# The last expert place's rows added to tile 0 from the chip, and tile 0 summed ahead of the overflow loop

## Chip, cores and metric

The kernel runs on one NeuronCore of a Trainium2 chip. The metric is the device time of one execution in microseconds (us), as the median of several. Lower is better.

## What is computed

One sequence of 512 tokens with 1024 features passes through two blocks. The first block is a modulated norm, an attention and state-space mixer, and a mixture of experts. The second block is another mixer (a gated recurrence, a dilated attention and a merge). The change touches the mixture of experts and the start of the second block. Of the reference, what matters is this:

```
logits = (h @ w_router + b_router)            # 512 tokens, 32 experts
top_val, top_idx = top_k(logits, 4); gates = softmax(top_val)
# each token goes through its 4 experts:
gu = x @ w1[e] + b1[e]; gate, up = split(gu)
y  = ((clip(up, -7, 7) + 1) * min(gate, 7) * sigmoid(1.702 * min(gate, 7))) @ w2[e] + b2[e]
moe[token] = sum over its 4 experts of gate * y
x = x + g2 * moe;  x = rmsnorm(x)
# second block
h = rms_norm(x, g_norm) * (1 + scale) + shift
v = h @ w_in_v ; ...
```

## The kernel before

**Places and passes.** The 32 experts are sorted on the chip by how many tokens chose them, and take 32 "places". A place has room for a fixed number of groups of 32 rows (`GROUPS_OF`: 5 groups for place 2, 4 for places 3 to 5, then 3, 2, and 1 group for place 31). `PLACES` (L36) is the order in which places are worked off. A pass handles at most 4 groups, so place 2 takes two passes (one of 4 groups, one of 1 group, with the same weights), and there are `NP` = 33 passes. Rows that find no room in their place would go to an overflow loop of up to 21 blocks of 128 rows. With these inputs none does, so the loop (three turns, each a test that fails) runs no block.

**Weights.** Each place has 12 chunks of 1 MB: 8 for the first product ("up", L931) and 4 for the second ("down", L939). `weight_plan` puts them in one list in the order of first use. SyncE (SP) loads chunk n into slot n mod 17, and waits before that until TensorE (PE) is done with chunk n-17 (`sp.wait_ge(sem("chunks used"), free)`, then the DMA, L470). PE works in this order: up of pass q, turning the rows of pass q+1 (L909), down of pass q-1, turning the hidden values of pass q (L947). A pass of 2 groups issues 16 matrix multiplies per up chunk in the trace, one of 1 group 8.

**Out and back.** The result of a pass is copied from PSUM by ScalarE (ACT, L1472) into `y_sb[q % 2]` and stored to `y_rows` in HBM in four quarters (L352). The last pass splits its quarters between ACT and SP. After the last pass all is gathered back: for each of four tiles of 128 tokens ("tile 0" to "tile 3") and each of the 4 choices, GpSimd (POOL) issues an indirect DMA that brings one row per token into `parts` (L2470, 16 in all, four per tile, on the queue q0). VectorE (DVE) multiplies by the gates and adds (`add_part`, L2171 and L2173).

**Start of the second block.** For each tile PE adds the second bias into PSUM (`second_bias`, L1043) and turns the sum on top of it (`turn_sum`, L1051). DVE adds it to x (`residual`, L2184), ACT squares (L1525), PE sums the squares (`norm_sums`, L1059), ACT takes the root, DVE the reciprocal (L2190), PE spreads it over the partitions (`spread_scale`, L1065), DVE scales (L2196), ACT shifts (L1534), and PE multiplies by the v weights (`v_rows`, L1077, one per half). The v weights are loaded by SP in two halves of 2 MB (`load_v`, L475): half 0 behind the last expert weights, half 1 after tile 0 is gathered. `keep_on(n, bank)` (L613) issues n multiplies whose result nobody reads. Every engine goes through its program in written order:

```
            second_bias(0)
            second_bias(1)
            second_bias(2)
            keep_on(2, 0)
            turn_sum(0)
            keep_on(2, 0)
            norm_sums(0)
            keep_on(2, 0)
            spread_scale(0)
            turn_sum(1)
            v_rows(0, 0)
            norm_sums(1)
            v_rows(0, 1)
```

## Time and profile before

| what | value |
|---|---|
| median of 3 runs | 1970.95 us (1969.44 to 1971.46) |
| the profiled execution's own time | 1973.86 us |
| its span in the trace | 1972.5 us |
| TensorE busy | 1911.1 us, 97% of the span |
| VectorE, ScalarE, GpSimd busy | 805.1, 423.4, 237.4 us |
| HBM traffic over the span | 283 GB/s |

The profiled execution took 1.4 us more than its span and 2.9 us more than the median. Times inside the trace count from the start of the span. The expert stage runs from about 335 to 1318 us, the second block's dense work from about 1347 us to the end. What follows is about 1170 to 1370 us.

### The profile page before, as it was taken

The page shows a single profiled execution, that of the slowest core. Times are in us where ns is not written, and L with a number is a line of the kernel's source. Part 1 is how long each engine was busy: PE and PEld are TensorE (multiplying, and loading weights), DVE is VectorE, ACT ScalarE, POOL GpSimd, SP SyncE. Part 2 cuts the span into 40 slices and gives each one's busy share as a digit, 9 for nine tenths or more (in the row PEclk, how much of TensorE's full clock was granted, in tenths as well). Part 3 has the DMA queues.
Part 4 walks back from the last instruction along what each step waited for, and adds up shares of the span by engine and source line. Part 5 has one row for each costly group of instructions (what it writes and reads, how often), then busy time and mean ns, then how long its engine had stood idle before and what let it go on. Part 6 is the DMA issues. An engine that isn't in the chain of part 4 may idle for free.

```text
span 1972.5 us, 37761 instructions
## 1 busy us (share of the span) xinstructions
PE 1911.1 (97%) x16223; PEld 1062.6 (54%) x16223; DVE 805.1 (41%) x1495; ACT 423.4 (21%) x914; POOL 237.4 (12%) x173
## 2 busy tenths in 40 slices
PE   8999998999999999999999999988999999999998
PEld 4455544343344334333433334335688888888887
DVE  5979875111011111111111011105567677654465
ACT  3323512111011101111101011102234444431102
POOL 0000000000000000000000000012443444360011
PEclk9999999999999999999999999999999999999999
DMA  8375787999999999999999999985121122122221
GB/s 343 121 280 197 283 327 300 420 419 420 420 420 419 421 402 421 419 421 419 421 420 419 420 392 367 420 351 207 65 90 67 69 78 79 67 86 86 86 86 64
DMA packets 103160, 552.85 MB, mean 280 GB/s; under 512 B 14224, under 2 KB 25232, under 8 KB 48208
## 3 DMA queue, kind: packets, MB, share of 16 engines
q1 hardware_dynamic: 81344, 516.84, 64.8%
q10 hardware_dynamic: 14592, 16.77, 2.4%
q0 software_dynamic: 7056, 16.79, 2.3%
q8 instruction: 131, 2.15, 0.4%
q14 instruction: 37, 0.30, 0.0%
HBM read 532.12 MB, written 26.08 MB: 283 GB/s over the span
## 4 chain that ended last, share of the span: by engine, by line
PE 78%; DMA 11%; SPq 5%; DVE 3%; issue 1%; ACT 1%; POOL 0%; ACTq 0%; POOLq 0%; DVEq 0%
PE psum L1118 24%; PE psum L931 23%; PE psum L939 11%; PE psum L600 7%; SPq L470 5%; DMA arena<-in_w 5%; PE psum L1077 3%; DMA work<-in_w 2%; DMA ring<-in_w 1%; DMA arena<-in_mod_slabs 1%; PE psum L924 1%; PE psum L947 1%; PE psum L909 1%; PE psum L1205 1%; PE psum L1224 1%
## 5 line engine op out<-in xcount | busy, mean ns | idle before, releaser
L931 PE MATMUL psum<-arena,ring 128*32 128x512 f32 x3816 | 425.7, 595 | 8.3 <-DMA arena<-in_w 7.6
L931 PEld LDWEIGHTS psum<-arena,ring 128*32 128x32 f32 x3816 | 124.9, 110 | 287.7 <-issue 285.4
L2120 DVE TENSOR_SCALAR h_t<-psum 128x512 f32<-128x512 f32 (+3 forms) x33 | 27.3, 828 | 562.6 <-PE psum L931 562.6
L939 PE MATMUL psum<-arena,h_t 128*32 128x256 f32 x3696 | 212.1, 380 | 6.1 <-DMA arena<-in_w 5.9
L1464 ACT ACTIVATE ring<-psum,mods,gain 128x64 f32<-128x64 f32 (+3 forms) x264 | 85.2, 427 | 598.0 <-PE psum L909 598.0
L1118 PE MATMUL psum<-ring 128*128 128x256 f32 x768 | 171.1, 379 | 0.0
L939 PEld LDWEIGHTS psum<-arena,h_t 128*32 128x32 f32 x3696 | 115.0, 110 | 101.8 <-issue 17.9
L2438 POOL DMA_INDIRECT ring<-h_rows,row_i x33 | 32.8, 995 | 1137.9 <-PE psum L909 830.9
L1118 PEld LDWEIGHTS psum<-ring 128*128 128x128 f32 x768 | 145.8, 190 | 20.1 <-issue 0.3
L1118 PE MATMUL psum<-h_t,ring 128*128 128x256 f32 x672 | 154.3, 379 | 0.3 <-ACT arena L1538 0.3
L1118 PEld LDWEIGHTS psum<-h_t,ring 128*128 128x128 f32 x672 | 126.4, 190 | 23.8 <-issue 7.7
L931 PE MATMUL psum<-ring 128*32 128x512 f32 x1176 | 133.5, 593 | 5.1 <-DMA ring<-in_w 5.1
L1118 PE MATMUL psum<-arena,ring 128*128 128x256 f32 x544 | 119.1, 379 | 0.0
L600 PE MATMUL psum<-h_t,ring 128*128 128x512 f32 x256 | 116.0, 607 | 2.6 <-ACT h_t L1284 2.6
L1118 PEld LDWEIGHTS psum<-arena,ring 128*128 128x128 f32 x544 | 103.3, 190 | 14.2 <-DVE arena L2271 0.2
L2131 DVE COPY h_t<-psum 128x512 f32<-128x512 f32 (+3 forms) x33 | 27.3, 828 | 157.5 <-PE psum L947 157.5
L931 PEld LDWEIGHTS psum<-ring 128*32 128x32 f32 x1176 | 37.7, 110 | 90.8 <-issue 90.8
L600 PEld LDWEIGHTS psum<-h_t,ring 128*128 128x128 f32 x256 | 48.4, 194 | 62.9 <-issue 61.4
L939 PE MATMUL psum<-ring,h_t 128*32 128x256 f32 x1344 | 77.1, 380 | 2.6 <-DMA ring<-in_w 1.8
L1472 ACT ACTIVATE work<-psum 128x512 f32<-128x512 f32 (+3 forms) x33 | 23.3, 707 | 235.0 <-PE psum L939 235.0
L1118 PE MATMUL psum<-work,ring 128*128 128x256 f32 x256 | 60.7, 380 | 1.8 <-DVE work L2271 1.8
L939 PEld LDWEIGHTS psum<-ring,h_t 128*32 128x32 f32 x1344 | 42.0, 110 | 34.9 <-DMA ring<-in_w 3.9
(483 smaller groups left out, 2164.5 us busy)
## 6 DMA issues: line engine op xcount, KB each, us to landing
arena<-in_w SPq DMA_DIRECT2D x272, 1024.0 KB, 27.4
ring<-in_w SPq DMA_DIRECT2D x90, 1024.0 KB, 27.2
ring<-in_pairs SPq DMA_DIRECT2D x40, 1024.0 KB, 4.9
work<-in_w SPq DMA_DIRECT2D x22, 1024.0 KB, 27.4
ring<-in_dot_slabs SPq DMA_DIRECT2D x40, 512.0 KB, 6.0
ring<-in_mod_slabs SPq DMA_DIRECT2D x6, 2048.0 KB, 11.4
ring<-in_proj_slabs SPq DMA_DIRECT2D x24, 512.0 KB, 4.3
y_rows<-arena SPq DMA_DIRECT2D x3, 3584.0 KB, 24.9
```

Of the source, the lines that this page charges most:

```text
L470: sp.dma_start(slot[s], source).then_inc(sem(f"weights {s} loaded"), 16)
L600: mm = pe.matmul(bank, ring[:, n % 4, k, :], src[:, k, :], start=(k == 0), stop=(k == KT - 1))
L909: mm = pe.matmul(psum[:, 4 + k // 4, (k % 4) * tokens:(k % 4 + 1) * tokens], src[rows, k * P:(k + 1) * P], identity[rows, rows], start=Tru ...
L931: mm = pe.matmul(psum[32 * j:32 * j + 32, g, :], x_e[:, c * tokens + g * TG:c * tokens + g * TG + TG], slot[s][:, j * S:(j + 1) * S], star ...
L939: mm = pe.matmul(psum[32 * j:32 * j + 32, 6 + g // 2, (g % 2) * 256:(g % 2) * 256 + 256], h_e[:, g * 256 + half * P + 32 * c:g * 256 + hal ...
L1077: mm = pe.matmul(psum[:, 4 + i, :], h_t[:, k, t * P:(t + 1) * P], ring[:, 4 * i + 4:4 * i + 8, k, :], start=(k == 0), stop=(k == KT - 1))
L1118: mm = pe.matmul(out, stationary[:, k, :], moving[:, k, :], start=(start and k == 0), stop=(k == 3), skip_group_check=True)
L1464: act.activation(x_e[:, k * tokens:(k + 1) * tokens], psum[:, 4 + k // 4, (k % 4) * tokens:(k % 4 + 1) * tokens], ACT.Identity, bias=mods[ ...
L1472: act.activation(dst[:, 0:256 * groups], src[:, 0:256 * groups], ACT.Copy, scale=1.0 / SWISH).then_inc(sem("y kept"), 1)
L2120: dve.tensor_scalar(gate, psum[:, 0:groups, 0:256], LIMIT, None, ALU.min).then_inc(sem("gate clipped"), 1)
L2131: dve.tensor_copy(h_e[:, 0:256 * groups], src[:, 0:256 * groups]).then_inc(sem("h_e kept"), 1)
L2438: pool.indirect_dma_start(out=x_g[n][0:rows, :], out_offset=None, in_=h_rows, in_offset=bass.IndirectOffsetOnAxis(ap=index, axis=0), bound ...
```

## The change

The order of places is changed in two entries: place 26 (2 groups) and place 31 (1 group) trade their positions, so that place 31 comes last and place 26 stands directly behind place 2.

The 32 rows of the last pass no longer reach tile 0 through HBM. Early on, DVE makes a matrix `last_hot` that holds, for each token of tile 0 and each row of the last pass, the gate if the token has that row, else 0; PE turns it, and after the last pass multiplies it with the rows in `y_sb[0]` straight into the PSUM banks of tile 0's bias (`rows_of_last_pass`). In the index list of tile 0's gathers those rows point out of bounds, which leaves them out. The rows are still stored for tiles 1 to 3.

Tile 0's four gathers are issued ahead of the overflow loop. They wait for all passes but the last to be stored and for the last but one weight chunk (`NEAR_END`) to be loaded. DVE sums tile 0 ahead of its loop, and PE turns that sum ahead of its loop. A block of the overflow loop would gather and sum tile 0 once more. The second half of the v weights no longer waits for tile 0's gathers. Behind the loop PE's order and DVE's order are new. The diff, cut to its core:

```diff
-PLACES = [0, 1, 16, 27, 15, 12, 29, 10, 18, 8, 11, 5, 3, 17, 22, 21, 9, 28, 19, 7, 4, 30, 25, 13, 14, 24, 20, 2, 31, 6, 23, 26]
+PLACES = [0, 1, 16, 27, 15, 12, 29, 10, 18, 8, 11, 5, 3, 17, 22, 21, 9, 28, 19, 7, 4, 30, 25, 13, 14, 24, 20, 2, 26, 6, 23, 31]
...
+_near = FOUND[(PASSES[-1][0], 10)]
+NEAR_END = (LOADS[_near][2], sum(load[2] == LOADS[_near][2] for load in LOADS[:_near + 1]))
...
             sp.wait_ge(sem("chunks used"), n_over * CHUNKS + NP * CHUNKS)
             sp.sem_inc(sem("held"), 1)
 
-            sp.wait_ge(sem("first parts 3 gathered"), 16)
             load_v(1)
...
+            def rows_of_last_pass(quarters):
+                for j in quarters:
+                    rows = slice(32 * j, 32 * j + 32)
+                    for half in range(2):
+                        mm = pe.matmul(psum[:, SUM_AT[0] + j // 2, (2 * (j % 2) + half) * P:(2 * (j % 2) + half + 1) * P], y_sb[0][rows, half * P:(half + 1) * P], last_by_row[rows, :],
+                                       start=False, stop=False, skip_group_check=True)
+                mm.then_inc(sem("first sum steps"), 1)
...
             down(NP - 1)
-            keep_on(5, 3)
+            pe.wait_ge(sem("b2 loaded"), 32)
+            second_bias(0)
+            pe.wait_ge(sem("first sum steps"), 1)
+            pe.wait_ge(sem("y kept"), NP)
+            rows_of_last_pass((0, 2))
+            pe.wait_ge(sem("first sum steps"), 2)
+            rows_of_last_pass((1, 3))
+            pe.wait_ge(sem("first sum steps"), 3)
+            pe.wait_ge(sem("parts summed"), 1)
+            turn_first_sum()
...
-            second_bias(0)
             second_bias(1)
+            norm_sums(0)
+            keep_on(5, 0)
+            spread_scale(0)
+            v_rows(0, 0)
+            turn_sum(1)
             second_bias(2)
-            keep_on(2, 0)
-            turn_sum(0)
-            keep_on(2, 0)
-            norm_sums(0)
-            keep_on(2, 0)
-            spread_scale(0)
-            turn_sum(1)
-            v_rows(0, 0)
             norm_sums(1)
...
+            for k in range(TOPK):
+                dve.wait_ge(sem(f"first parts {k} gathered"), 16)
+                if k < TOPK - 1:
+                    then(first_part(k))
+                else:
+                    first_part(k).then_inc(sem("parts summed"), 1)
             n_over = dve.value_load(plan_i[0:1, EXPERTS:EXPERTS + 1], min_val=0, max_val=MAXO)
...
+            residual(0)
+            tile_scale(0)
+            tile_scaled(0)
             for k in range(TOPK):
-                add_part(0, k)
-            residual(0)
-            for k in range(3):
                 add_part(1, k)
-            tile_scale(0)
-            add_part(1, 3)
-            tile_scaled(0)
             residual(1)
...
+            pool.wait_ge(sem("chunks used"), STEP[(NP - 1, 7)])
+            pool.wait_ge(sem(f"weights {NEAR_END[0]} loaded"), 16 * NEAR_END[1])
+            pool.wait_ge(sem("y 0 stored"), 64 * (NP // 2))
+            pool.wait_ge(sem("y 1 stored"), 64 * (NP // 2))
+            gather_first_parts()
             n_over = pool.value_load(plan_i[0:1, EXPERTS:EXPERTS + 1], min_val=0, max_val=MAXO)
```

How instructions now stand on PE, in the part from the end of the last pass to the first v product. Before, behind the loop (the last `REGISTER_ALU` is the wait for the last rows, L1043 the bias of three tiles, L613 `keep_on`, L1051 `turn_sum`, L1059 `norm_sums`, L1065 `spread_scale`, L1077 `v_rows`):

```order
L1081 REGISTER_ALU
L1043 MATMUL psum<-h_t,ring 128x128 x24
L613 MATMUL psum<-consts 128x512 x2
L1051 MATMUL psum<-consts,arena 128x128 x8
L613 MATMUL psum<-consts 128x512 x2
L1059 MATMUL psum<-par,h_t 128x2 x8
L613 MATMUL psum<-consts 128x512 x2
L1065 MATMUL psum<-consts,par 128x128
L1051 MATMUL psum<-consts,arena 128x128 x8
L1077 MATMUL psum<-ring,h_t 128x512 x8
```

Now, ahead of the loop (L945 is down, L1019 the bias, L1027 the last pass's rows, L1033 the turning of tile 0's sum, L1050 the load of the overflow count, L619 `keep_on`, which the loop issues in each of its three turns):

```order
L945 MATMUL psum<-arena,h_t 32x256 x16
L1019 MATMUL psum<-h_t,ring 128x128 x8
L1027 MATMUL psum<-h_t,work 128x128 x8
L1033 MATMUL psum<-consts,arena 128x128 x8
L1050 TENSOR_LOAD plan_i
L1050 ISA x2
L1051 UNCONDITIONAL_BRANCH
L619 MATMUL psum<-consts 128x512
```

and behind the loop (L1103 `norm_sums`, L1109 `spread_scale`, L1121 `v_rows`, L1095 `turn_sum`):

```order
L1124 REGISTER_ALU
L1019 MATMUL psum<-h_t,ring 128x128 x8
L1103 MATMUL psum<-par,h_t 128x2 x8
L619 MATMUL psum<-consts 128x512 x5
L1109 MATMUL psum<-consts,par 128x128
L1121 MATMUL psum<-ring,h_t 128x512 x8
L1092 REGISTER_ALU
L1095 MATMUL psum<-consts,arena 128x128 x8
L1019 MATMUL psum<-h_t,ring 128x128 x8
L1103 MATMUL psum<-par,h_t 128x2 x8
```

The turning of tile 0's sum moved ahead of the loop's three `keep_on`, the six filling multiplies of `keep_on` around `turn_sum(0)` and `norm_sums(0)` became five behind `norm_sums(0)` (each of these counts as two in the trace), `turn_sum(1)` moved behind the first v product, and the third bias moved in behind that.

The second place is the pair of passes behind place 2's first pass. Before (L931 is up, L909 turns the rows of the next pass, L939 is down, L947 turns hidden values, L918 the first bias): the second pass of place 2, then place 31 with one group (32 rows, `x12`, `x4`, `x16` with four multiplies per chunk), then the rows of place 6 are turned and the down product of place 2's second pass follows:

```order
L909 MATMUL psum<-consts,ring 128x32 x8
L939 MATMUL psum<-arena,h_t 32x256 x64
L939 MATMUL psum<-ring,h_t 32x256 x64
L947 MATMUL psum<-consts,h_t 128x128 x2
L918 MATMUL psum<-work,cols 32x512 x4
L931 MATMUL psum<-arena,ring 32x512 x12
L931 MATMUL psum<-work,ring 32x512 x4
L931 MATMUL psum<-arena,ring 32x512 x16
L909 MATMUL psum<-consts,ring 128x96 x8
L939 MATMUL psum<-arena,h_t 32x256 x16
```

Now, with place 26 and two groups there (L937 is up, L945 down, L915, L953, L930 as L909, L947, L924 before):

```order
L915 MATMUL psum<-consts,ring 128x64 x8
L945 MATMUL psum<-arena,h_t 32x256 x64
L930 MATMUL psum<-work,cols 32x512 x4
L945 MATMUL psum<-ring,h_t 32x256 x64
L953 MATMUL psum<-consts,h_t 128x128 x2
L937 MATMUL psum<-arena,ring 32x512 x24
L937 MATMUL psum<-work,ring 32x512 x8
L937 MATMUL psum<-arena,ring 32x512 x32
L915 MATMUL psum<-consts,ring 128x96 x8
L945 MATMUL psum<-arena,h_t 32x256 x16
```

The up product of this pass doubled from 32 to 64 multiplies, and everything behind it on PE, the down product of place 2's second pass first, stands behind twice as many.

## Rows read from the trace of the kernel before

**Rows 1.** Windows: busy time of each engine, granted PE clock, DMA share, GB/s.

```profile
1180.00:1190.00 10.00, 10.00 (x156) 5.26 (x152) 3.80 (x4) 3.38 (x9) 0.99 (x1) 1.00 0.40 137
...
1300.00:1310.00 10.00, 7.66 (x128) 3.96 (x128) 0.86 (x3) 0.60 (x1) 0.00 (x0) 1.00 1.02 422
```

**Rows 2.** Timeline of PE: start us, us, line, operation, tile, count.

```profile
1211.45 2.78 PE L931 MATMUL psum<-arena,ring 128*32 128x512 f32 x24
...
1218.46 0.88 PE L909 MATMUL psum<-consts,ring 96*128 96x96 f32 x8
...
1252.99 8.96 PE L931 MATMUL psum<-arena,ring 128*32 128x512 f32 x80
```

**Rows 3.** Line L470, three loads: duration ns, first and last start us.

```profile
L470 SPq DMA_DIRECT2D arena<-in_w x1: 332/332/332, 1189.8 to 1189.8; - x1
...
L470 SPq DMA_DIRECT2D arena<-in_w x1: 333/333/333, 1198.1 to 1198.1; - x1
...
L470 SPq DMA_DIRECT2D arena<-in_w x1: 333/333/333, 1220.5 to 1220.5; - x1
```

**Rows 4.** DMA view, the same three loads: KB, us from issue to landing.

```profile
arena<-in_w SPq DMA_DIRECT2D x1, 1024.0 KB, 6.2
...
arena<-in_w SPq DMA_DIRECT2D x1, 1024.0 KB, 27.6
...
arena<-in_w SPq DMA_DIRECT2D x1, 1024.0 KB, 8.6
```

**Rows 5.** Chain that ended last, in order of time: start us, us, what.

```profile
1315.86 1.98 PE psum L939 x32
...
1318.90 4.43 DMA y_rows<-work
...
1333.20 9.12 DMA arena<-y_rows,slot_i
...
1347.18 2.05 PE psum L1051 x16
...
1366.65 6.87 PE psum L1077 x16
```

**Rows 6.** Timeline of all engines from the last pass to the v products.

```profile
1308.17 1.76 ACTq L352 DMA_DIRECT2D y_rows<-work  x4
...
1317.73 5.42 PE L613 MATMUL psum<-consts 128*128 128x512 f32 x12
...
1324.17 0.95 POOL L2470 DMA_INDIRECT arena<-y_rows,slot_i  x1 [103.07 <-DMA y_rows<-work]
...
1327.92 0.93 POOL L2470 DMA_INDIRECT arena<-y_rows,slot_i  x1 [0.30 <-issue]
...
1334.20 1.28 DVE L2173 SCALAR_TENSOR_TENSOR arena<-arena,cols 128x1024 f32<-128x1024 f32 x1 [0.17 <-DMA arena<-y_rows,slot_i]
...
1335.54 3.79 PE L1051 MATMUL psum<-consts,arena 128*128 128x128 f32 x16 [4.13 <-DVE arena L2173]
...
1340.52 0.63 ACT L1525 ACTIVATE h_t<-x_t 128x512 f32<-128x512 f32 x1 [1.08 <-DVE x_t L2184]
...
1341.91 1.84 PE L1059 MATMUL psum<-par,h_t 128*128 128x2 f32 x16
...
1346.00 0.32 PE L1065 MATMUL psum<-consts,par 128*128 128x128 f32 x1 [0.42 <-DVE par L2190]
...
1382.21 1.71 PE L1043 MATMUL psum<-h_t,ring 32*128 32x128 f32 x16
```

**Rows 7.** DMA queue of the stores, 1316.5 to 1317: packets, MB, share.

```profile
q10 hardware_dynamic: 4, 0.00, 0.5%
```

**Rows 8.** DMA queues of gathers (q0) and v weights (q1), 1336 to 1338.

```profile
q0 software_dynamic: 128, 0.43, 53.3%
q1 hardware_dynamic: 93, 0.38, 51.3%
```

**Rows 9.** Windows, as in group 1, behind the first turned sum.

```profile
1341.00:1341.90 0.90, 0.90 (x3) 0.35 (x2) 0.00 (x0) 0.88 (x2) 0.60 (x2) 0.85 0.97 387
```

More of the change, by code:

```diff
@@ L47 @@
 PLACE_ROWS = TG * FIRST_GROUP[-1]
+LAST_ROW = PLACE_ROWS - TG
+assert PASSES[-1][2] == 1 and NP % 2 == 1
 FIRST_PASS = {}
@@ L985, in tensor_engine @@
                 if q == 1:
-                    pe.wait_ge(sem("routing (DVE)"), GATES_TURNED)
+                    pe.wait_ge(sem("routing (DVE)"), LAST_SET)
+                    for j in range(4):
+                        mm = pe.matmul(psum[32 * j:32 * j + 32, 3, 0:P], last_hot[:, 0, :], identity, start=True, stop=True, skip_group_check=True)
+                    mm.then_inc(sem("routing (PE)"), 1)
                 if q + 1 < NP:
@@ L1003, in tensor_engine, with second_bias, turn_first_sum @@
                     turn_h(groups)
-            down(NP - 1)
-            keep_on(5, 3)
+            def second_bias(t):
+                a = SUM_AT[t]
+                if t == 3:
+                    pe.wait_ge(sem("moe added"), 4)
+                for k in range(KT):
+                    rows = slice(EXPERTS * (k // 4), EXPERTS * (k // 4) + EXPERTS)
+                    mm = pe.matmul(psum[:, a + k // 4, (k % 4) * P:(k % 4 + 1) * P], b2_sb[rows, (k % 4) * P:(k % 4 + 1) * P], gates_t[rows, t * P:(t + 1) * P],
+                                   start=(k % 4 == 0), stop=False, skip_group_check=True)
+                mm.then_inc(sem("bias in banks" if t else "first sum steps"), 1)
+            def rows_of_last_pass(quarters):
[5 more added lines that the diff above has]
+                mm.then_inc(sem("first sum steps"), 1)
+            def turn_first_sum():
+                for k in range(KT):
+                    mm = pe.matmul(psum[:, SUM_AT[0] + k // 4, (k % 4) * P:(k % 4 + 1) * P], parts[:, 0, k * P:(k + 1) * P], identity, start=False, stop=True, skip_group_check=True)
+                    if k % 4 == 3:
+                        mm.then_inc(sem("first sum steps"), 1)
+            down(NP - 1)
+            pe.wait_ge(sem("b2 loaded"), 32)
[8 more added lines that the diff above has]
+            turn_first_sum()
             n_over = pe.value_load(plan_i[0:1, EXPERTS:EXPERTS + 1], min_val=0, max_val=MAXO)
@@ L2181, in residual @@
                     if k % 4 == 0:
-                        dve.wait_ge(sem("sum turned"), 2 * t + k // 4 + 1)
+                        if t:
+                            dve.wait_ge(sem("sum turned"), 2 * t + k // 4 - 1)
+                        else:
+                            dve.wait_ge(sem("first sum steps"), n_over * 5 + (k // 4 + 4))
+                            dve.sem_inc(sem("held"), 1)
                     x_part = x_t[:, k, t * P:(t + 1) * P]
```

101 lines of the change are left out of this document (73 added, 28 removed).

## The prediction

> **What bounds the kernel now.** I read the windows of the expert stage first, to see which of loading and multiplying is the slower. At 1300 to 1310 us the DMA share is full (1.02, 422 GB/s) while PE is busy 7.66 of 10 us: here the weights set the time. At 1180 to 1190 us it is the reverse: PE is busy all 10 us and the DMA share is 0.40 [rows 1]. Those are the two passes of place 2, whose weights are used twice; no slot came free, so SP could not load. So the weight stream has been starved once already, right before the position where the change puts more work.
>
> Then I read the chain of waits, to see what sets the gap between the experts and the second block. The last weight chunk starts on PE at 1315.86; I call that W and count from it. PE is done 2 us later, the last rows are stored and land (4.4 us), POOL issues gathers, tile 1's fourth one is issued at 1333.20 and takes 9.1 us to land, and at 1347.18 `turn_sum(1)` starts [rows 5]. From there PE runs without a gap, through both v products of tile 0, to the first one of tile 1 at 1366.65, which is W+50.8 [rows 5]. As PE stays dense after that, I take it that a shift of this product is a shift of the end.
>
> **The change, part by part: the traded places.** PE works off the eight up chunks behind place 2's second pass from 1211.45 to 1218.46, 7.0 us with one group; then come the rows of place 6 and the down product of place 2's second pass [rows 2]. With two groups five such chunks take 8.96 us [rows 2], so eight take 14.2 (less the last one's tail) and that down product comes 7.2 us later. Who waits for it? Its first chunk holds the slot into which SP loads the sixth up chunk of place 6 (17 further in the list). Before, SP issued that load at 1220.5, when the down chunk was done, and it landed 8.6 us later, at 1229.1; the load ahead of it was issued at 1198.1 and landed 27.6 us later, at 1225.7 [rows 3, 4]. In between SP issued nothing, since all slots were taken. Now the load is issued at about 1227.7, when the queue has been empty for 2.0 us. That is the lower bound of the loss. The upper bound is a load that also met an empty queue, the first one behind the starved stretch: issued at 1189.8, landed 6.2 us later [rows 3, 4]; with that, 1233.9 against 1229.1, a loss of 4.8 us. I take 3.7, nearer the row of the same case, since some of those 6.2 us were still spent on older transfers. Later loads follow one behind the other: the next three wait for the other chunks of that down product, within 4 us, the eight behind them for the up chunks of the two-group pass, which is over by then. The stream is full from there to the end [rows 1], so W itself moves: **+3.7 us** (2.0 to 4.8). No gain is possible from this edit before W: the bytes are the same. After W it saves half of the last down chunk, 1 us of PE that tile 0 doesn't wait for.
>
> **Tile 0's sum, from W.** The gathers now wait for the stores of the last but one pass. Those were issued at 1308.17 and their queue still moved its last packets between 1316.5 and 1317 [rows 6, 7]; so it is this store, at W+1.0, and not the last but one chunk, that releases them. From the landing of a store to the first gather there were 0.84 us (1323.33 to 1324.17) [rows 5, 6], so the first starts at W+1.8, where it was at W+8.3. From that issue to the start of `turn_sum(0)` it took 11.4 us (1324.17 to 1335.54) [rows 6], which gives T = W+13.2 as the lower bound. But before, nothing else was loaded meanwhile; now, by the program, SP issues the second half of the v weights right behind its two stores, beside the gathers. With such a load beside it a gather took 9.1 us to land [rows 5], without 6.3 (1327.92 to 1334.20) [rows 6]: 2.8 more, T = W+16.0 at most. I take the middle, **T = W+14.7**; before it was W+19.7. So tile 0's sum gains 5.0 us. Behind the new waits stand, on POOL, the loop and the other twelve gathers, which need the last stores (W+7.5 before) anyway; on DVE its loop and all of tile 0's work; on PE everything.
>
> Beside each other, q0 and q1 moved 0.43 and 0.38 MB in 2 us, an even split [rows 8]. The Trainium skill speaks against the early start in just this way (DMA: Bandwidth & Descriptors, "Issuing engines are not separate DMA queues"): transfers issued by POOL and SP run on the same 16 engines and interleave. By that rule the gathers don't get time of their own, and T would be the late end, W+16.0; by the undisturbed row it would be W+13.2.
>
> **From T to the first v product.** PE has stood idle for some 10 us at T. After 4.1 idle us before, the same 16 multiplies took 3.79 us at half clock, against 2.05 for tile 1 [rows 5, 6], and full clock came back in 1341.0 to 1341.9 (0.85 on the mean), 5.5 to 6.4 us after they began [rows 9]. So 3.8 us again, T+3.8. Then come three `keep_on`, six multiplies that stood ahead of T before: 12 take 5.42 [rows 6], 0.45 each, two of them at half clock: 3.6, T+7.4. Loading the overflow count and three turns of the loop have no row of their own; below they are hidden under the queued multiplies (0), above I allow 1.5; I take 0.5, T+7.9. The bias of tile 1, 1.6 [rows 6]: T+9.5. DVE, ACT have long made the squares (before 5.6 us after T, at 1341.15 [rows 6]), so up to 3.9 us of DVE's own loop stay hidden here. `norm_sums(0)`, 1.8: T+11.3. Ten filling multiplies, 4.5: T+15.8. They hide the root and the reciprocal. The spread, 0.3 [rows 6], then one scaling and one shift, for which I take 0.7: v starts at T+16.8 = W+31.5.
>
> From the first v product to tile 1's took 17.4 us (1349.23 to 1366.65) [rows 5]. Now `turn_sum(1)`, 2.0, and the third bias, 1.6, stand in this dense stretch, where the second one was free before: 21.0. Tile 1's sum, four operations of at most 1.28 [rows 6], is hidden under the first v product's 6.9, and its gathers come before; they would show if they landed later than the start of that product. So tile 1's v starts at W+52.5 against W+50.8: the tail is **1.7 us longer**. Bounds: T gives -1.5 to +1.3; full clock and a free loop give -3.1, a slow one and slower fillers +2.0. Tail -2.9 to +5.0. The routing work added on DVE (some 15 small operations) and PE at the first two passes lies in stretches where they wait for weights or each other, at nothing; uncovered it would be 3 us.
>
> Sum: 3.7 + 1.7 = **+5.4 us**. The profiled execution's 1973.86 would become 1979.3; it stood 2.9 above the median, and from 1970.95 it is **1976.4**.
>
> **The rivals.** (B) Not slower: the weight queue isn't starved. If the late load lands by 1230, since the five chunks ahead of it are drawn out by stores and gathers, W doesn't move and only the tail counts: 1972.7. For it: the loads ahead landed late with other queues beside them. Against: all of them had landed at 1225.7. It decides from the point where place 6's sixth up chunk lands by 1230. (C) The early start works better: the gathers go with the last but one chunk, as the wait written there says, one chunk (1 MB at 422 GB/s, 2.5 us) ahead of W and so 4.3 us earlier; W moves all the same: 1972.1. Against: the packets of the store [rows 7]. (D) The early start is eaten by the traffic: three queues at once stretch tile 0's gathers and the last stores, T at W+19.7 as before, 5 us more: 1981.4. (E) PE keeps its clock through the wait: 3.1 off, 1973.3. The Trainium skill (TensorE: Matmul & The Clock Gate, Part 1) has an idle array fall to 1.2 GHz, which is against E and agrees with the half clock in the rows.
>
> **How the numbers follow.** A measurement can tell about 0.2%, 3.9 us, from no change. My forecast has 0.52 (about a quarter of it, by its bounds, under +3.9), B 0.16, C 0.1, D 0.1, E 0.07, something unforeseen 0.05. Slower: 0.39 + 0.1 + 0.02 = 0.51. Faster needs B or C together with the low end of the tail: 0.13. The rest, 0.36, is no change. The sums of the bounds are -0.9 and +9.8. With D at the top and B with a short tail at the bottom the range is 1969.5 to 1980.5.
>
> **What would show it.** In the trace after: the DMA share falls under full somewhere at 1222 to 1234 and the load of place 6's sixth up chunk is issued at about 1227.7 and lands at 1232 to 1234; the last chunk starts on PE at about 1319.6; the first gather of tile 0 starts 1.8 us later and DVE ends the sum 14.7 after it; PE idles until then and turns at half clock in 3.8; v starts 31.5 behind the last chunk. Wrong would be: a full DMA share throughout (B), gathers that start ahead of the last chunk (C), or a first v product less than 28 us behind it.

## The result and the profile after

The changed kernel takes **1992.69 us** (median of 6 runs, 1987.71 to 1994.63); the kernel before took 1971.56 us beside it (1969.44 to 1973.04). The ratio is **1.0101**, with a 95% interval of 1.0087 to 1.0114: about 21 us slower, where the prediction had 5.4. The profiled span grew from 1972.5 to 1992.9 us, by 20.4, and the mean granted clock fell from 0.993 to 0.981.

The chain that ended last answers to [rows 5] (start us, us, what):

```profile
1314.25 8.51 DMA y_rows<-work
1327.53 9.81 DMA arena<-y_rows,slot_i
1338.87 3.38 PE psum L1033 x16
1343.11 3.77 issue
1346.88 3.75 PE psum L619 x4
1350.63 3.02 PE psum L1019 x16
1353.65 3.50 PE psum L1103 x16
1357.15 6.97 PE psum L619 x10
1365.20 7.11 PE psum L1121 x16
...
1386.47 6.87 PE psum L1121 x16
```

Tile 1's first v product is at 1386.47, where it was at 1366.65: 19.8 of the 20.4 us are lost by here. The fourth row is new: for 3.77 us PE waits for nothing that the profile shows, inside the overflow loop, between the filling multiplies of its first turn and the next ones. Before, the same loop showed a pause of 0.53 us, behind a queue of twelve multiplies (on PE's timeline; in brackets the idle time ahead and what ended it):

```profile
1323.68 1.96 PE L613 MATMUL psum<-consts 128*128 128x512 f32 x4 [0.53 <-issue]
```

The rows behind the new stop are long: the bias (L1019) took 1.6 us before, the norm's sums (L1103) 1.8, ten fillers (L619) would take 4.5.

The windows over that stretch say why (busy us of PE, PEld, DVE, ACT, POOL with counts; then granted clock, DMA share, GB/s):

```profile
1342.00:1345.00 3.00, 1.11 (x5) 0.28 (x3) 1.31 (x5) 2.05 (x3) 1.89 (x3) 1.00 1.03 408
1345.00:1350.00 5.00, 3.12 (x4) 1.17 (x4) 0.00 (x0) 0.49 (x1) 0.00 (x0) 0.51 1.04 411
1350.00:1355.00 5.00, 5.00 (x24) 4.22 (x23) 0.00 (x0) 0.00 (x0) 0.00 (x0) 0.50 0.59 237
1355.00:1360.00 5.00, 5.00 (x15) 3.45 (x15) 0.16 (x1) 0.26 (x1) 0.00 (x0) 0.50 0.00 0
```

The clock had just come back (1.00, 2.4 GHz) when PE stopped; behind the stop it is at 1.2 GHz, and stays there from 1350 to 1360 although PE is busy all of these 10 us.

Ahead of that, two things are late. In the windows the weight stream stands half still where it ran full before:

```profile
1220.00:1230.00 10.00, 10.00 (x120) 3.90 (x116) 1.80 (x3) 3.20 (x9) 0.99 (x1) 1.00 0.49 176
```

And the timeline shows the late load, the last weight chunk (L945) and tile 0's way to its sum (start us, us, engine, line, what; in brackets the wait ahead of it):

```profile
1227.35 1.20 SPq L477 DMA_DIRECT2D arena<-in_w  x2
...
1320.65 1.93 PE L945 MATMUL psum<-arena,h_t 128*32 128x256 f32 x16 [0.81 <-DMA arena<-in_w]
...
1323.65 0.99 POOL L2530 DMA_INDIRECT arena<-y_rows,slot_i  x1 [95.75 <-DMA y_rows<-work]
...
1326.39 0.41 SPq L482 DMA_DIRECT2D ring<-in_v_slabs  x1
...
1337.43 1.28 DVE L2203 SCALAR_TENSOR_TENSOR arena<-arena,cols 128x1024 f32<-128x1024 f32 x1 [1.42 <-DMA arena<-y_rows,slot_i]
...
1338.87 3.38 PE L1033 MATMUL psum<-consts,arena 128*128 128x128 f32 x16 [10.67 <-DVE arena L2203]
```

One profile's absolute times carry the chance of what lies ahead: the tenth gather of rows for the experts, some 800 us earlier, was issued anywhere from 507.9 to 514.4 us in the kernels below. So this table counts W from that gather (511.45 before, 511.03 after), and the rest step by step from PE's timeline, in us: W is the start of the last weight chunk, T that of tile 0's turn, v0 and v1 those of the first v products of tiles 0 and 1.

| kernel | gather to W | W to T | T to v0 | v0 to v1 |
|---|---|---|---|---|
| before | 804.4 | 19.7 | 13.5 | 17.4 |
| changed | 809.6 | 18.2 | 26.3 | 21.1 |
| swap_alone | 809.9 | 19.6 | 14.2 | 17.4 |
| v1_late | 809.5 | 15.0 | 22.3 | 22.8 |
| loop_first | 809.6 | 19.5 | 11.5 | 22.8 |
| short_body | 810.0 | 18.2 | 16.5 | 22.8 |
| fill_behind | 809.4 | 19.6 | 23.1 | 22.8 |
| tail_warm | 810.6 | 14.0 | 11.9 | 20.7 |
| two_groups | 805.8 | 16.6 | 10.7 | 23.9 |
| lean | 804.4 | 17.5 | 9.8 | 22.8 |
| before_tail | 804.6 | 19.7 | 7.9 | 22.4 |

The sums of the first two rows, 855.0 and 875.2, differ by 20.2: the table holds the whole loss.

### The profile page after: what moved, and what is told of

Same layout as the page of the kernel before. It is cut to its first block, busy times and chain, and to the rows that moved or that the text cites. A ratio compares the mean times of both kernels' runs of the same rounds, so it can differ in the third digit from the quotient of the medians.

```text
span 1992.9 us, 37818 instructions
## 1 busy us (share of the span) xinstructions
PE 1923.7 (97%) x16235; PEld 1073.3 (54%) x16235; DVE 807.6 (41%) x1510; ACT 423.3 (21%) x914; POOL 237.0 (12%) x173
## 4 chain that ended last, share of the span: by engine, by line
PE 77%; DMA 9%; SPq 9%; DVE 3%; issue 1%; ACT 1%; ACTq 0%; POOL 0%; POOLq 0%; DVEq 0%
PE psum L1157 24%; PE psum L937 22%; PE psum L945 10%; SPq L477 8%; PE psum L606 7%; DMA arena<-in_w 5%; PE psum L1121 3%; DMA ring<-in_w 1%; DMA arena<-in_mod_slabs 1%; PE psum L930 1%; PE psum L1244 1%; PE psum L1263 1%; PE psum L915 1%; PE psum L953 1%; DMA h_rows<-ring 1%
## 5 line engine op out<-in xcount | busy, mean ns | idle before, releaser
L937 PE MATMUL psum<-arena,ring 128*32 128x512 f32 x3832 | 427.0, 595 | 8.0 <-DMA arena<-in_w 7.3
L937 PEld LDWEIGHTS psum<-arena,ring 128*32 128x32 f32 x3832 | 125.3, 110 | 286.7 <-issue 284.5
L2164 DVE TENSOR_SCALAR h_t<-psum 128x512 f32<-128x512 f32 (+3 forms) x33 | 27.3, 828 | 556.0 <-PE psum L937 556.0
L945 PE MATMUL psum<-arena,h_t 128*32 128x256 f32 x3712 | 214.9, 383 | 7.3 <-DMA arena<-in_w 7.3
L945 PEld LDWEIGHTS psum<-arena,h_t 128*32 128x32 f32 x3712 | 116.0, 110 | 104.9 <-issue 19.4
L937 PE MATMUL psum<-ring 128*32 128x512 f32 x1160 | 131.7, 593 | 4.5 <-DMA ring<-in_w 4.5
L2175 DVE COPY h_t<-psum 128x512 f32<-128x512 f32 (+3 forms) x33 | 27.3, 828 | 159.7 <-PE psum L953 159.7
L937 PEld LDWEIGHTS psum<-ring 128*32 128x32 f32 x1160 | 37.3, 110 | 89.4 <-issue 89.3
L945 PE MATMUL psum<-ring,h_t 128*32 128x256 f32 x1328 | 76.5, 380 | 3.9 <-DMA ring<-in_w 3.4
L945 PEld LDWEIGHTS psum<-ring,h_t 128*32 128x32 f32 x1328 | 41.3, 110 | 36.8 <-DMA ring<-in_w 5.8
```

Of the source, the lines that this page charges most:

```text
L937: mm = pe.matmul(psum[32 * j:32 * j + 32, g, :], x_e[:, c * tokens + g * TG:c * tokens + g * TG + TG], slot[s][:, j * S:(j + 1) * S], star ...
L945: mm = pe.matmul(psum[32 * j:32 * j + 32, 6 + g // 2, (g % 2) * 256:(g % 2) * 256 + 256], h_e[:, g * 256 + half * P + 32 * c:g * 256 + hal ...
L2164: dve.tensor_scalar(gate, psum[:, 0:groups, 0:256], LIMIT, None, ALU.min).then_inc(sem("gate clipped"), 1)
L2175: dve.tensor_copy(h_e[:, 0:256 * groups], src[:, 0:256 * groups]).then_inc(sem("h_e kept"), 1)
```

## The experiments

Theory A has three parts: the traded places starve the weight stream; the v weights beside the gathers stretch these; and PE stops behind the jump over the overflow block's code, no longer hidden, and works at half clock behind that. Each part had a rival of its own. Ratios are to the kernel before, run beside each kernel; what a run gains on the changed kernel is the difference of the two ratios.

**The traded places alone** (`swap_alone`), in the kernel before:

```diff
-..., 20, 2, 31, 6, 23, 26]
+..., 20, 2, 26, 6, 23, 31]
```

> The kernel before, with only the two places traded. Theory A (the loss has two parts: 4.8 us because the weight stream starves behind the two-group pass, and some 15 us behind the last chunk): the late load is issued at about 1227.5, the last chunk starts on PE about 4.8 us later than before, the rest is as before less about 1 us for the lighter last pass: 3.6 to 4.8 us above the kernel before, 1975 to 1976.5. Rival (the starved stretch is made up later and all of the loss comes from the new end): within 1 us of the kernel before.

Measured: 1976.63 us, 1.0025 (1.001 to 1.004), some 4.3 us more. The last chunk and tile 1's first v product, on PE's timeline:

```profile
1319.78 1.94 PE L939 MATMUL psum<-arena,h_t 128*32 128x256 f32 x16 [1.68 <-DMA arena<-in_w]
...
1370.95 4.46 PE L1077 MATMUL psum<-ring,h_t 128*128 128x512 f32 x10
```

The product comes 51.2 us behind the chunk, as before (50.6). So theory A holds and the rival falls: what this edit costs lies ahead of W, 5.5 us by the table, and nothing of it is given back, not even the 1 us that the lighter last pass was expected to save.

**Another order** (`other_order`), meant to take that cost away again:

```diff
-..., 25, 13, 14, 24, 20, 2, 26, 6, 23, 31]
+..., 25, 13, 23, 24, 20, 2, 26, 6, 14, 31]
```

> The changed kernel with places 14 and 23 traded as well, so that the three groups of place 14 stand behind place 2 instead of ahead of it. Theory A (what the traded places cost is the time for which the weight stream has no free slot, behind place 2's two passes; a tally of chunks against slots has the first of these two stops shrink by some 10 us and the second stay): the last weight chunk starts on PE 4 to 7 us earlier than in the changed kernel (1320.7), the kernel takes as much less, 1985 to 1989. Rival B (a place with one group at the end is what costs, whatever stands ahead of it, since the last chunks then come faster than they can be loaded): the last chunk stays within 1.5 us of 1320.7 and the time within 2 us of the changed kernel.

Measured: 1992.89 us, 1.0123 (1.0101 to 1.0146), no gain. The windows (as above) and the last chunk:

```profile
1180.00:1190.00 10.00, 10.00 (x124) 4.26 (x120) 1.94 (x2) 0.60 (x1) 0.00 (x0) 1.00 0.52 180
1220.00:1230.00 10.00, 10.00 (x126) 4.13 (x120) 3.81 (x5) 3.60 (x10) 0.98 (x1) 1.00 0.53 197
1250.00:1300.00 50.00, 50.00 (x624) 20.69 (x620) 8.28 (x11) 7.72 (x21) 0.00 (x0) 1.00 1.01 419
```

```profile
1318.94 1.93 PE L945 MATMUL psum<-arena,h_t 128*32 128x256 f32 x16 [3.18 <-DMA arena<-in_w]
```

Theory A's tally fails here. The first stop of the stream shrank by 1.4 us, not by ten (share 0.52, 0.38 in the changed kernel; (0.52 - 0.38) x 10 / 1.02); the second stayed; and with the three groups behind place 2, PE is now busy all of the 50 us in which it had some 4 to spare (46.0 in the changed kernel). From the gather, W came 1.6 us earlier, where 4 to 7 were expected; the time did not follow. (The profiled execution is the fastest of the four, 1990.03 us, so its trace speaks for the others only in part.) That the busy PE is what held W back is not shown. The rival, that the place with one group costs by itself, isn't shown by this either.

**The v weights behind the gathers** (`v1_late`): the removed wait put back.

```diff
+            sp.wait_ge(sem("first parts 3 gathered"), 16)
             load_v(1)
```

> The changed kernel, with SP waiting again for tile 0's fourth gather before it loads the second half of the v weights. Theory A (that load, side by side with the gathers, stretches them): tile 0's last gather lands 2.5 to 3.5 us earlier than 1337.4, and the time falls by as much, to about 1989.5. Rival (the gathers are held up by the first half of the v weights and by their own late start): less than 1 us.

Measured: 1988.28 us, 1.0078 (1.0053 to 1.0104), some 4 us less than the changed kernel, though the two intervals overlap; the trace is clearer. DVE's last sum and the turn on the timeline:

```profile
1336.09 1.28 DVE L2204 SCALAR_TENSOR_TENSOR arena<-arena,cols 128x1024 f32<-128x1024 f32 x1 [0.75 <-DMA arena<-y_rows,slot_i]
...
1337.52 3.75 PE L1034 MATMUL psum<-consts,arena 128*128 128x128 f32 x16 [7.48 <-DVE arena L2204]
```

The last chunk began at 1322.49 here, so T is W+15.0 instead of W+18.2. That part of theory A holds. The way from T to the first v product fell too, from 26.3 to 22.3 us, with a stop of 2.67 us in the loop; why the stop is shorter here is not shown.

**The wait behind the loop** (`loop_first`): in the changed kernel, PE's wait for tile 0's sum and its turn move behind the overflow loop.

```diff
-            pe.wait_ge(sem("parts summed"), 1)
-            turn_first_sum()
             n_over = pe.value_load(...)
...
+            pe.wait_ge(sem("parts summed"), 1)
+            turn_first_sum()
             pe.wait_ge(sem("y kept"), n_over + NP)
```

> The changed kernel, with PE's wait for tile 0's sum and its turning put behind the overflow loop, so that the loop's first turn and its three keep_on fall into the wait for the gathers. Theory A (the 3.8 us in which PE issues nothing between the loop's first and second turn, and the six multiplies of the loop, stand on the path only because they now come behind the sum): 8 us less than the changed kernel, about 1984 to 1985. Rival (what costs is the half clock, and without those multiplies it stays half for longer): 3 to 5 us less, 1988 to 1990.

Measured: 1982.33 us, 1.0057 (1.0038 to 1.0076), some 9 us less than the changed kernel. PE's timeline:

```profile
1335.61 3.75 PE L619 MATMUL psum<-consts 128*128 128x512 f32 x4 [5.27 <-issue]
1339.16 2.26 PE L1033 MATMUL psum<-consts,arena 128*128 128x128 f32 x16
1341.35 1.71 PE L1019 MATMUL psum<-h_t,ring 32*128 32x128 f32 x16
1343.09 2.09 PE L1101 MATMUL psum<-par,h_t 128*128 128x2 f32 x16
1345.04 4.54 PE L619 MATMUL psum<-consts 128*128 128x512 f32 x10
```

The stop is still there, 5.27 us, but it lies in the wait for the gathers. The fillers behind it run while PE would wait, and from the bias on all is at full clock: 1.71, 2.09 and 4.54 us, where the changed kernel took 3.02, 3.50 and 6.97.

**PE kept busy during the wait** (`keep_warm`):

```diff
+            keep_on(12, 3)
             pe.wait_ge(sem("parts summed"), 1)
             turn_first_sum()
```

> The changed kernel, with 12 more filling multiplies (keep_on, about 10.5 us) between the last pass's rows and the wait for tile 0's sum, so that PE doesn't stand idle there. Rival (half clock is the main cost): turning takes 2.05 us, bias, sums and fillers run at full clock, 8 to 9 us less than the changed kernel, about 1984. Theory A (the gap of 3.8 us in the loop lets the clock fall again): only the turning and the loop's multiplies are shorter, 2 to 4 us less, 1989 to 1991.

Measured: 1992.4 us, 1.0098 (1.0072 to 1.0125), no gain. PE's timeline:

```profile
1340.41 1.95 PE L1033 MATMUL psum<-consts,arena 128*128 128x128 f32 x16
...
1347.56 3.00 PE L619 MATMUL psum<-consts 128*128 128x512 f32 x4 [4.34 <-issue]
1350.48 3.09 PE L1019 MATMUL psum<-h_t,ring 32*128 32x128 f32 x16
```

The turn is at full clock (1.95 us), but the stop in the loop comes all the same, and behind it the clock is at half again. So the half clock follows the stop, not the idle wait ahead of the turn. The expected 2 to 4 us did not come: with the fillers ahead of it the turn begins 19.4 us behind the last chunk instead of 18.2, 0.8 us after DVE's last sum is done, and the first v product stands 44.2 us behind that chunk instead of 44.6.

**What the stop hangs on** (`short_body`): the loop turns as before, but jumps over next to nothing; the block's work on PE is left out.

```diff
                 with pe.If(turn_at * TURN < n_over):
-                    with pe.Fori(0, TURN) as block:
...
-                        turn_first_sum()
+                    keep_on(1, 3)
```

> The changed kernel, but PE's loop over overflow blocks has a single filling multiply in the place of the block's whole code (bias, turns, twelve chunks, the redone sum). No block overflows with these inputs, so the loop's three turns do what they did, and only the code that is jumped over is short; the block's work on PE is left out, and with other inputs the kernel would not compute the reference. Theory A (the 3.8 us in which PE stands in the loop are the time to get the code behind the jump over the block's long code, and the half clock after it, through bias, sums and fillers, follows from that stop): the stop is under 1 us, the clock is full from the end of the loop on, the first v product starts 16 to 19 us after tile 0's turn begins (26.3 in the changed kernel), and the kernel takes 7 to 10 us less than the changed one, 1982 to 1986. Rival B (the stop comes from reading the overflow count, from the loop's own counting, or from the traffic of the gathers, none of which has changed): the stop stays at 3 to 5 us, and the time at that of the changed kernel within 2 us.

Measured: 1982.34 us, 1.0058 (1.0039 to 1.0078), some 8 us less than the changed kernel. PE's timeline from the turn on:

```profile
1338.35 3.75 PE L1033 MATMUL psum<-consts,arena 128*128 128x128 f32 x16 [10.69 <-DVE arena L2170]
1341.89 3.93 PE L619 MATMUL psum<-consts 128*128 128x512 f32 x6
1345.75 1.71 PE L1019 MATMUL psum<-h_t,ring 32*128 32x128 f32 x16
1347.38 1.95 PE L1070 MATMUL psum<-par,h_t 128*128 128x2 f32 x16
```

All six fillers of the loop stand in one group, with no stop, and the work behind them is at full clock. The turns, the count that is read and the traffic are the same; only the length of the skipped code differs. So the stop hangs on that length, and the rest of the way is as the prediction had it: 16.5 us from T to the first v product, 16.8 predicted. In the changed kernel one packet of 0.02 MB of an instruction queue (q8) moves between 1343.5 and 1344.0, in the stop; in `short_body` none moves on that queue from 1336 to 1350. This agrees with the Trainium skill (Runtime: NRT & Kernel Launch, "Instruction fetch mechanics"): a taken branch to code outside the window that is at hand makes the engine fetch that code first. How long the stop lasts is not explained by this: with the long code and no fillers ahead of the loop it took from 2.04 us (`combo_order`) to 5.27 us (`loop_first`).

**The stop under a queue of multiplies** (`fill_behind`), in the changed kernel:

```diff
             turn_first_sum()
+            keep_on(6, 0)
             n_over = pe.value_load(...)
```

> The changed kernel with twelve filling multiplies more, between the turn of tile 0's sum and the overflow loop: more work on the path, but PE is busy while the jump over the block's code is on its way, as ten such multiplies kept it before the change. Theory A (the stop in the loop goes under a queue of multiplies, and with it the half clock of the 13 us behind it): the stop is under 1 us; the turn takes 3.8 at half clock, the twelve 6.0, the loop's six 2.6, the bias 1.7, the sums 2.0, the ten fillers 4.5 at full clock, and the first v product starts 21 to 24 us after the turn begins (26.3 in the changed kernel): 1988 to 1991, faster in spite of more work. Rival B (the code is only asked for when PE's sequencer gets there, so that the stop comes behind the fillers, whole): 6 us are added and the stop stays, the first v product 28 us or more behind the turn, 1994 or more.

Measured: 1991.35 us, 1.0109 (1.0094 to 1.0124). PE's timeline:

```profile
1341.12 8.89 PE L619 MATMUL psum<-consts 128*128 128x512 f32 x18
1349.94 1.71 PE L1019 MATMUL psum<-h_t,ring 32*128 32x128 f32 x16
...
1353.41 6.20 PE L619 MATMUL psum<-consts 128*128 128x512 f32 x10
```

Twelve fillers more and the loop's six stand in one group without a stop: as theory A has it, the code comes while PE works off its queue. The first v product starts 23.1 us behind the turn, with 5 us more work ahead of it than in the changed kernel (26.3). So rival B falls. In the time the gain drowns, and the intervals of the two kernels overlap: T came 1.4 us later and tile 1's v product another 1.7 later behind v0, so from W to that product it is 65.5 us against 65.6.

**All remedies of the tail together** (`combo`, and `combo_order` with the other order): `loop_first` and `v1_late`, the first bias between the last two weight chunks, and the bias of tile 2 in the place of the ten fillers.

```diff
-            keep_on(5, 0)
+            second_bias(2)
```

> The changed kernel with four moves: PE waits for tile 0's sum behind the overflow loop; SP loads the second half of the v weights once tile 0's last gather has landed; the first bias is multiplied between the last two weight chunks, so that the loop begins 3 us earlier; the five fillers ahead of the first v product give way to the bias of tile 2. Theory A (the losses of the tail are separate: the loop's stop and the half clock behind it 8 to 10 us, the traffic beside the gathers 2.5 to 3.5, the surplus of the fillers 2 to 4): the first v product starts 26 to 30 us after the last weight chunk (44.6 in the changed kernel), 1974 to 1979. Rival B (with the gathers earlier, the loop's stop is late again, or the clock falls in the shorter wait for the root and v runs at half clock): the first v product comes later than 31 us behind the last chunk, 1980 or more.

> The kernel combo with places 14 and 23 traded as well. If both theories on the weight stream and on the tail hold, the gains add: 5 to 7 us less than combo, 1967 to 1973, at the time of the kernel before (about 1972) or a little under it. If a place with one group at the end costs by itself, or the tail is bound by something else, within 2 us of combo.

Measured: 1977.75 us, 1.0043 (1.003 to 1.0055), 11 to 12 us less than the changed kernel, and 1982.73 us, 1.0058 (1.0038 to 1.0078). The two intervals overlap: the other order gains nothing here either. In `combo` the first v product stands 28.9 us behind the last chunk, of which 14.7 at half clock behind a stop of 4.39 us in the loop. Hence:

**And warm** (`tail_warm`):

```diff
+            keep_on(6, 3)
             n_over = pe.value_load(...)
...
+            second_bias(1)
             pe.wait_ge(sem("parts summed"), 1)
             turn_first_sum()
+            second_bias(2)
```

> The kernel combo, with twelve filling multiplies ahead of the loop, the bias of tile 1 ahead of the wait for tile 0's sum, the bias of tile 2 right behind that sum's turn, and four fillers behind the sums for the norm. Theory A (what is left of the tail in combo, 14.7 us from the turn's start to the first v product and 9.0 for that product, is work at half clock behind the loop's stop of 4.4 us): no stop over 1 us, the turn at full clock (2 us), the first v product 8 to 10 us behind it and 22 to 25 us behind the last weight chunk, itself in 7.1 us: 6 to 9 us less than combo, 1968 to 1972, at or a little under the kernel before. Rival B (the fillers only push the loop's stop behind tile 0's sum, or the clock falls all the same during the wait for the gathers): the turn takes over 3 us or starts more than 15.5 us behind the last chunk, and the time stays within 3 us of combo.

Measured: 1975.84 us, 1.0031 (1.0019 to 1.0043); no more than some 2 us less than `combo`, where 6 to 9 were expected, though in the traces the way from W to tile 1's first v product shrank by 6.6 us (46.6 against 53.2); why the medians differ by less is not shown. PE's timeline:

```profile
1324.89 6.28 PE L620 MATMUL psum<-consts 128*128 128x512 f32 x14
1331.47 1.97 PE L620 MATMUL psum<-consts 128*128 128x512 f32 x4 [0.30 <-issue]
...
1335.63 2.05 PE L1037 MATMUL psum<-consts,arena 128*128 128x128 f32 x16 [0.55 <-DVE arena L2206]
```

The stop is 0.30 us and the turn at full clock, 14.0 us behind the last chunk. From the turn to v0 it is 11.9 us, where 8 to 10 were expected: from 1342 to 1346 the clock is at 0.50 again, with PE busy. Tile 1's first v product is 46.6 us behind it, 4.0 less than before. So the tail now gains, and the way to W (6.2 us longer than before by the table, the early bias included) takes more than that.

**The early gather without the trade** (`two_groups`): on the old order the last pass has two groups, so 64 rows are added from the chip.

```diff
-LAST_ROW = PLACE_ROWS - TG
+LAST_ROW = PLACE_ROWS - 2 * TG
...
+                        for g in range(2):
+                            mm = pe.matmul(..., y_sb[0][rows, 256 * g + half * P:256 * g + (half + 1) * P], last_by_row[rows, g * P:(g + 1) * P], ...)
```

and **the kernel before with only its tail in a better order** (`before_tail`):

```diff
             second_bias(2)
-            keep_on(2, 0)
+            keep_on(6, 0)
             turn_sum(0)
...
-            turn_sum(1)
             v_rows(0, 0)
+            turn_sum(1)
```

> The kernel tail_warm on the order of places from before the change: the last pass then has two groups, so 64 rows instead of 32 are added to tile 0's sum from the chip (two small matrices in the place of one, sixteen multiplies of 32 rows more, ahead of the overflow loop). Two fillers fewer stand ahead of the loop and behind the norm's sums, two more ahead of these. Theory A (of what tail_warm still loses, the traded places are the larger part, 5.2 us from the tenth gather of rows to the last weight chunk, and the early gather of tile 0 pays by itself once PE is kept at full clock): the last chunk starts on PE 804 to 806 us behind the tenth gather of rows (804.4 before, 810.6 in tail_warm), the first v product 21 to 25 us behind the last chunk (33.4 before), and the kernel takes 1963 to 1969, 0.1 to 0.4 per cent less than the kernel before. Rival B (the early gather only works with a small last pass: with 64 rows the work ahead of tile 0's turn, or the stores of a two-group pass beside the gathers, is late): the turn starts over 16 us behind the last chunk and the time is 1970 or more.

> The kernel before, with nothing of the change but the order of the tail: DVE makes tile 0's scale ahead of tile 1's sum, PE turns tile 1's sum behind tile 0's first v product, and eight fillers more stand ahead of the wait for tile 0's sum, two fewer behind it. Theory A (the early gather is worth something beyond the better order of the tail): tile 0's sum starts to turn 19 to 20 us behind the last chunk as before, at full clock in 2 us, the first v product starts 29 to 31 us behind the last chunk (33.4), tile 1's first one 49 to 50.5 (50.8): 0.5 to 2.5 us less than before, 1967.5 to 1971, and so 2 us or more above two_groups. Rival B (all of what two_groups may gain is the order of the tail): the time of two_groups within 1.5 us.

Measured: 1972.43 us, 1.0009 (0.9994 to 1.0023), and 1972.79 us, 1.0007 (0.9997 to 1.0018). Neither can be told from before, and they not from each other. In `two_groups` the chunk is nearly back in its place (805.8 us behind the gather, 804.4 before), but PE is the late one, as its rival had it: DVE's last three sums end at 1330.79, and the turn starts at 1334.39.

```profile
1326.87 3.92 DVE L2216 SCALAR_TENSOR_TENSOR arena<-arena,cols 128x1024 f32<-128x1024 f32 x3 [1.34 <-DMA arena<-y_rows,slot_i]
...
1334.39 1.05 PE L1040 MATMUL psum<-consts,arena 128*128 128x128 f32 x7
```

**With PE's surplus taken out** (`lean`, `lean_late`): the first bias behind the first of the last four chunks, two `keep_on` ahead of the loop instead of five, the bias of tile 2 back behind tile 1's turn; `lean_late` has its two `keep_on` behind the loop.

> The kernel two_groups with the first bias behind the first of the last four chunks instead of the third, four fillers instead of ten ahead of the overflow loop, and the bias of tile 2 back behind tile 1's turn. In two_groups tile 0's sum was ready on DVE 13.0 us behind the last chunk, but its turn began 3.6 us later, behind PE's own fillers, loop and bias. Theory A (the early gather of tile 0 gains what it was meant to once PE is not the one that is late): the turn starts 13 to 14.5 us behind the last chunk, the first v product 21 to 24, tile 1's first one 43 to 47 (50.8 before), the last chunk itself 804 to 805.5 us behind the tenth gather of rows; 2 to 5 us less than the kernel before, whose median was 1972.0 with two_groups at 1972.4. Rival B (another step takes the place of the wait, so that tile 1's first v product comes 48 us or more behind the last chunk): within 2 us of before.

> The kernel lean with no fillers ahead of the overflow loop, and four behind the bias of tile 1 instead. Theory A (what hides the jump over the block's code is any queue of multiplies, and the 3.4 us of the last rows' 32 multiplies are nearly enough): the stop in the loop is under 1.5 us, and the turn starts as in lean within 0.7 us. Rival B (only fillers right ahead of the loop hide it): the stop is 3 us or more, the clock falls to half behind it, and the first v product comes 3 to 6 us later than in lean.

Measured: 1974.66 us, 1.0013 (0.9999 to 1.0027), and 1977.02 us, 1.002 (1.0008 to 1.0032). PE's timeline of `lean`:

```profile
1331.83 2.07 PE L621 MATMUL psum<-consts 128*128 128x512 f32 x4 [1.66 <-issue]
...
1335.46 2.05 PE L1040 MATMUL psum<-consts,arena 128*128 128x128 f32 x16
...
1352.23 1.95 PE L1099 MATMUL psum<-consts,arena 128*128 128x128 f32 x16
1354.11 1.71 PE L964 MATMUL psum<-h_t,ring 32*128 32x128 f32 x16
...
1357.55 8.81 PE L1125 MATMUL psum<-ring,h_t 128*128 128x512 f32 x16
```

Here W is about 1318.0 (half of a group of two chunks, 1316.15 to 1319.89). The first v product starts 27.3 us behind it, 5.9 sooner than before, and tile 1's 50.1, only 0.5 sooner. Between the two lie tile 1's turn (1.95), the bias of tile 2 (1.71) and a product of 8.81 instead of 7.11 us: 5.4 us in all. Rival B holds: it had 48 us or more for tile 1's product. Before, these two lay ahead of v0, in PE's waits; an earlier v0 uncovers them. In `lean_late` the stop in the loop is 3.87 us, and v0 comes 1.2 us later from W than in `lean`: four fillers right ahead of the loop hide all but 1.66 us of the stop, the last rows' multiplies alone don't, though it costs less than its rival said.

No version beats the kernel before; `two_groups`, `before_tail` and `lean` can't be told from it.

## Why the prediction was wrong

Its direction was right, its size a quarter of the real one. By its steps:

- **The trade of places: mechanism right, size too small.** The late load was issued at 1227.35 (1227.7 predicted). W moved by 4.8 us in absolute times, the upper bound, where 3.7 were taken; from the tenth gather it is 5.2. The windows afterwards show the price: the share of 1.02 at 1220 to 1230 before, as it stood elsewhere in [rows 1], against 0.49 after, is (1.02 - 0.49) x 10 / 1.02 = 5.2 us of stream. In `swap_alone` the share is 0.47 there, 5.4 us, and W moved by 5.5. The prediction counted the delay of one late load.
- **The release of the gathers: right in kind.** It is the store, not the chunk, that releases them, and the first gather starts at W+3.0 instead of W+1.8. The store, issued 7.7 us ahead of W before [rows 5, 6] and after, landed at W+2.1 (1314.25 + 8.51 in the chain) instead of W+1.0.
- **T: outside its bounds.** W+18.2, where 13.2 to 16.0 was given. 1.2 us are the release, the other 2.3 the stretch from the first gather to the turn, 15.2 instead of 12.9. Without the v weights beside the gathers (`v1_late`) the stretch takes 12.0 us and T is W+15.0, so this load costs 3.2 us. The prediction's own rows had 2.8 for it; it took the middle between a gather alone and a gather beside one load, and so half of that. The Trainium skill's rule that it cited (DMA: Bandwidth & Descriptors, "Issuing engines are not separate DMA queues") pointed to the late end, and the trace agrees with that direction: gathers issued from 1324 to 1328 took 5.6 us to land before, 5.5 in `v1_late` (1325 to 1330), and 8.4 in 1323 to 1330 now.
- **From T to the first v product: the step that failed.** 26.3 us instead of 16.8. By starts on the timeline: the turn 3.2 (3.8 predicted); the loop with its fillers 8.5 (3.6 + 0.5); the bias 3.0 (1.6); the norm's sums 3.4 (1.8); the fillers 7.0 (4.5); the rest 1.2 (1.0). "Loading the overflow count and three turns of the loop", for which 0.5 with an upper bound of 1.5 was taken, was a stop of 3.8 us. The prediction named the cover, the queued multiplies, but not that the wait for tile 0's sum empties that queue, and its upper bound came from no row. Behind the stop the half clock cost the bias, the sums and the fillers 5.5 us (1.4 + 1.6 + 2.5); the prediction had the clock come back and stay. With the stop taken out (`short_body`) the step takes 16.5 us, so its other terms were right in sum.
- **From the first v product to tile 1's: right.** 21.1 instead of 21.0.
- **The routing work added at nothing: 0.2 us.** PE turns the new matrix at 364 us, where it waits for nothing, while the prediction had it wait there. From the fourth gather of rows for the experts to the fifth it took 18.5 us, and 18.3 in the three kernels without that work (18.8 where the last pass has two groups). The table above starts behind it.
- **The rivals:** the queue was starved (B falls), the gathers went with the store (C falls), PE lost its clock (E falls). D, gathers stretched by traffic, was the one that came nearest, to T at W+18.2 instead of W+19.7; none had the loop in it. D's own time, 1981.4, lay outside the stated range of 1969.5 to 1980.5.

The misses add up: 1.1 for W, 3.5 for T, 9.5 for the way to v0 and 0.1 behind it are 14.2 of the 14.4 us that tile 1's v product missed its forecast by.

## What to carry to other kernels

Before moving a wait ahead of a loop or a jump, ask what its sequencer's time was hidden under: a jump over long code that shows 0.5 us under queued multiplies cost 2.0 to 5.3 here where no fillers stood ahead of it, and a stop on PE is paid twice when the clock falls with it. An earlier start gains only what was idle: before the change PE's waits from W to tile 1's product added up to 5.9 us (0.53, 4.13, 0.42 and 0.86), and the half clock behind the longest of them to some 2.8 more (3.79 and 2.95 us, where `before_tail` has 1.95 and fillers of 1.97), so no reordering there, short of dropping fillers, had much more than that to win. And an order of transfers that starves a full stream was priced better by the missing share of the stream (5.2 us, and W moved by 5.2) than by the delay of one transfer (3.7 us in the prediction).

## What the runs showed that was not expected

PE can stay at half clock while it is busy without a pause: 10 us at 0.50 in the changed kernel, with the rows above, and the same in `keep_warm`. In `loop_first`, behind a stop of 5.27 us, the same groups ran at full clock. So why the half clock stays for that long behind one stop and not behind another is open. Also, in ten of the sixteen kernels tile 0's second v product took 8.81 us instead of 7.11; in `lean`, with PE busy throughout, the windows show the half clock in that product, and the full one again 2 us later:

```profile
1358.00:1360.00 2.00, 2.00 (x3) 0.67 (x2) 1.96 (x2) 0.00 (x0) 0.00 (x0) 0.50 0.00 0
1360.00:1362.00 2.00, 2.00 (x5) 0.82 (x4) 1.97 (x3) 0.00 (x0) 0.00 (x0) 0.74 0.00 0
```

It is absent in the kernel before, in the changed one and in `swap_alone`, `keep_warm`, `other_order` and `tail_warm`. What brings it about was not found; it is 1.7 us of what the better tails give back.
